# A decoder layer on eight cores: the first inputs and weights loaded in four pieces instead of two

**Trace summary.** How to read it: one execution, slowest core, us unless ns; L and a number is a source line. 1 busy time by engine, 2 the same in 40 slices (tenths; PEclk the granted TensorE clock), 3 DMA queues, 4 the chain that set the end, 5 groups by cost and what they waited for, 6 DMA issues and landing times.

```text
span 263.3 us, 2873 instructions; the slowest of 8 cores (256.3 to 263.3 us)
## 1 busy us (share of the span) xinstructions
PE 226.8 (86%) x1130; PEld 116.3 (44%) x1130; DVE 121.9 (46%) x204; ACT 62.4 (24%) x101; POOL 96.3 (37%) x124
## 2 busy tenths in 40 slices
PE   0299899999999309999999999997999999997681
PEld 0146787543567307888634633433333333331220
DVE  0658999409814699996994132005001022110005
ACT  1066137701029101330134430502002022100000
POOL 3134889999879997873104000000000000000000
PEclk9999999999888655888888888886788888999997
DMA  7999999999999985443989999999999999999941
GB/s 177 218 348 332 291 311 334 340 335 322 352 337 324 343 302 187 162 159 146 312 270 311 331 346 326 357 329 345 340 342 345 334 346 330 326 337 344 304 167 40
DMA packets 12142, 77.68 MB, mean 295 GB/s; under 512 B 1488, under 2 KB 1872, under 8 KB 3296
## 3 DMA queue, kind: packets, MB, share of 16 engines
q1 hardware_dynamic: 11520, 76.81, 88.3%
q10 hardware_dynamic: 608, 0.67, 1.0%
HBM read 77.22 MB, written 0.26 MB: 294 GB/s over the span
## 4 chain that ended last, share of the span: by engine, by line
PE 49%; POOL 26%; DMA 16%; DVE 5%; issue 3%; ACT 1%; SPq 0%; DVEq 0%
PE ps L313 29%; DMA u_room<-in_units 10%; DMA ring<-in_xT 5%; POOL tmp L671 4%; POOL tmp L674 4%; PE ps L295 4%; PE ps L296 3%; PE ps L297 3%; POOL powers L673 3%; POOL powers L672 3%; POOL powers L670 3%; POOL powers L675 2%; PE ps L288 2%; PE ps L319 2%; POOL phase_r L672 2%
## 5 line engine op out<-in xcount | busy, mean ns | idle before, releaser
L313 PE MATMUL ps<-ring,x_room 128*64 128x512 f32 x160 | 41.0, 663 | 3.8 <-DMA ring<-in_units 3.8
L295 PE MATMUL ps<-w_parts,x_parts 128*128 128x512 f32 x72 | 31.3, 434 | 12.0 <-POOL w_parts L728 10.7
L296 PE MATMUL ps<-w_parts,x_parts 128*128 128x512 f32 x72 | 30.3, 420 | 0.0
L297 PE MATMUL ps<-w_parts,x_parts 128*128 128x512 f32 x72 | 30.1, 419 | 0.0
L760 ACT ACTIVATE w_parts<-ring 128x1024 fp32r<-128x1024 f32 x19 | 20.0, 1059 | 40.3 <-PE ps L297 37.8
L313 PEld LDWEIGHTS ps<-ring,x_room 128*64 128x64 f32 x160 | 11.9, 150 | 31.3 <-issue 24.7
L1163 DVE TENSOR_SCALAR x_room<-ps,vec 128x64 f32<-128x64 f32 x16 | 4.5, 284 | 41.6 <-PE ps L288 41.2
L313 PE MATMUL ps<-ring,xo 128*64 128x512 f32 x96 | 23.5, 642 | 0.0
L295 PEld LDWEIGHTS ps<-w_parts,x_parts 128*128 128x128 f32 x72 | 14.9, 207 | 17.9 <-issue 13.3
L728 POOL TENSOR_TENSOR w_parts<-ring,w_parts 128x1024 fp32r<-128x1024 f32 x8 | 19.6, 2462 | 4.3 <-ACT w_parts L760 4.2
L1133 DVE BATCH_NORM_STATS2 small<-ps 128x6 f32<-128x512 f32 x2 | 1.4, 700 | 37.6 <-PE ps L335 25.1
(11 more groups left out here) (224 smaller groups left out, 347.7 us busy)
## 6 DMA issues: line engine op xcount, KB each, us to landing
ring<-in_units SPq DMA_DIRECT2D x53, 1024.0 KB, 16.2
x_room<-in_units SPq DMA_DIRECT2D x6, 1024.0 KB, 18.6
u_room<-in_units SPq DMA_DIRECT2D x3, 1024.0 KB, 16.7
bu_room<-in_units SPq DMA_DIRECT2D x3, 1024.0 KB, 17.1
kv_room<-in_units SPq DMA_DIRECT2D x2, 1024.0 KB, 15.0
ring<-in_xT SPq DMA_DIRECT2D x2, 512.0 KB, 9.4
ring<-in_units SPq DMA_DIRECT2D x2, 512.0 KB, 12.4
ring<-in_xT SPq DMA_DIRECT2D x1, 1024.0 KB, 16.0
```

Source lines behind the costliest of these rows:

```text
L295: pe.matmul(dst, lhs[0], rhs[0], start=start, stop=False)
L296: pe.matmul(dst, lhs[0], rhs[1], start=False, stop=False)
L297: return pe.matmul(dst, lhs[1], rhs[0], start=False, stop=stop)
L313: last = pe.matmul(ps[h * OWN:(h + 1) * OWN, b, :], rows, w[:, h * HALF:(h + 1) * HALF], start=start, stop=stop)
```

**Timings so far.**

- time, median of 3 runs: 263.75 us (262.43 to 264.29)
- profiled execution, span: 263.3 us (cores 256.3 to 263.3)
- TensorE busy: 226.8 us, 86%
- VectorE busy: 121.9 us, 46%
- GpSimd busy: 96.3 us, 37%
- ScalarE busy: 62.4 us, 24%
- DMA: 77.68 MB in 12142 packets, mean 295 GB/s
- chain that ended last: PE 49%, POOL 26%, DMA 16%, DVE 5%

**Computes.**

```python
proj = jnp.einsum("bsd,dn->bsn", x, w_in[l])
gate_pre, conv_in, u, q = jnp.split(proj, splits, axis=-1)
gates = jax.nn.sigmoid(gate_pre + b_gate[l]).reshape(bsz, s, N_BRANCH, d)
cb, cc, ch = jnp.split(conv_in, 3, axis=-1)
y_a = jnp.einsum("bsc,cd->bsd", cb * causal_dwconv(cc * ch, conv_w[l]), w_conv_out[l])
y_s = jax.nn.gelu(s5_mixer(u, ...))
glu_a, glu_b = jnp.split(jnp.einsum("bsc,cn->bsn", y_s, w_glu[l]), 2, axis=-1)
y_b = glu_a * jax.nn.sigmoid(glu_b)
y_c = memory_cross_attention(q, mem, w_kv[l], w_xattn_out[l])
merged = gates[:, :, 0] * y_a + gates[:, :, 1] * y_b + gates[:, :, 2] * y_c
x = layer_norm(ALPHA * x + jnp.einsum("bsd,de->bse", merged, w_out[l]), ln1_g[l], ln1_b[l])
hdn = jnp.square(jax.nn.relu(jnp.einsum("bsd,df->bsf", x, w_up[l]) + b_up[l]))
x = layer_norm(ALPHA * x + jnp.einsum("bsf,fd->bsd", hdn, w_down[l]) + b_down[l], ln2_g[l], ln2_b[l])
```

**Patch.** x0 and u0 are loaded in four pieces each of one contraction block (128 partitions x 512 float32, 256 KB), block by block and in turn, with a semaphore for each piece; before, it was two pieces each of two blocks (512 KB). TensorE waits for block 0 and then for block 1. ScalarE, which splits blocks 2 and 3 in one instruction for x0 and one for u0, waits for both pieces of the tensor.

```diff
-        unit_in, first_in = several("unit_in", N_PLACES), several("first_in", 4)
+        unit_in, first_in = several("unit_in", N_PLACES), several("first_in", 8)
...
             if n in (FIRST["x0"], FIRST["u0"]):
-                engine.wait_ge(first_in[n], 16)
-                engine.wait_ge(first_in[n + 2], 16)
+                for kt in range(KS):
+                    engine.wait_ge(first_in[n + 2 * kt], 16)
...
-            pe.wait_ge(first_in[0], 16)
-            pe.wait_ge(first_in[1], 16)
             for kt in range(KS // 2):
+                pe.wait_ge(first_in[2 * kt], 16)
+                pe.wait_ge(first_in[2 * kt + 1], 16)
                 x_rows = raw_kts(FIRST["x0"], S)[:, kt, :]
                 w = raw_kts(FIRST["u0"], CW)[:, kt, :]
...
-            for i in range(2):
+            for kt in range(KS):
                 for n in (FIRST["x0"], FIRST["u0"]):
-                    at = slice(i * HALF_UNIT, (i + 1) * HALF_UNIT)
+                    at = slice(kt * S, (kt + 1) * S)
                     src = xT_in[0] if n == FIRST["x0"] else units_in[0]
-                    sp.dma_start(raw_half(n, i), src[:, at]).then_inc(first_in[n + 2 * i], 16)
+                    sp.dma_start(places[PLACE[n]][:, at], src[:, at]).then_inc(first_in[n + 2 * kt], 16)
...
-            act.wait_ge(first_in[2], 16)
+            act.wait_ge(first_in[4], 16)
+            act.wait_ge(first_in[6], 16)
             copy(x0h, raw_kts(FIRST["x0"], S)[:, KS // 2:, :], s.x_hi)
-            act.wait_ge(first_in[3], 16)
+            act.wait_ge(first_in[5], 16)
+            act.wait_ge(first_in[7], 16)
             copy(u0_parts[0], raw_half(FIRST["u0"], 1), s.u0_hi)
```

**Estimate beforehand.** The prediction took one chain without TensorE, from x0's second half to GpSimd's powers and the first low half of kv, to bound the start. It summed 263.75 - 0 + 1.0 = 264.8 us, range 262.2 to 267.2.

**After the run.** Run time went up by 0.98%.

The changed kernel took 265.54 us (264.16 to 266.15, 7 runs) beside 263.75 us (262.43 to 266.19, 7 runs) for the kernel before: ratio 1.0098, 95% interval 1.0065 to 1.013. In a second comparison, of 4 runs and 13, it took 264.02 beside 261.48 us: ratio 1.0136, 1.0073 to 1.0199. It is about 1% slower. By the mean over the eight cores it is 259.82 beside 257.00 us there, 1.1%. Ratios, intervals and mean core spans are of fast runs alone, without those in which part of the cores ran long at a lower clock, while medians are of all runs.

What follows compares the result with a forecast made beforehand.

Steps and rivals of the forecast that it cites:

- TensorE's earlier start: At the kernel's start, TensorE's first matmul may leave 11.50 us by 2 to 4 us, becoming idle time; worth 0.
- The last landing moves by 1 us: At the first loads, the last landing and the start of GpSimd's powers were taken as 1 us later.
- 512 more packets: In the first loads, 2 MB go in 1,024 packets of 2 KB, not 512 of 4 KB: at most 2.5 us.
- the last block of x0 behind one more block of weights: In the first loads, x0's last block stands behind 256 KB more of weights; no separate time given.
- The reason for going down to 1 us: At the start, packets do not bound the kernel all the time, so 1 us was taken, not at most 2.5.
- The prediction's chain: At the start, x0 at 15.27 us, first weights' low part 17.79 to 20.13, VectorE's small operations, GpSimd's powers at 24.65.
- Nothing later takes the delay back or multiplies it: Behind 98 us, where TensorE waits for GpSimd's row, the 1 us of delay stays as it is.

**Why the prediction was right in direction and range, and what it missed.**

It forecast 264.8 us (range 262.2 to 267.2) and a cost of 1.0 us; 265.54 us was measured, 1.8 us more by the medians, and the averaged core spans say 2.8 us. The main cause is that the last pieces of the first inputs and weights land later, and with them one serial row of work starts later: the second half of x0 landed 2.4 us later (12.47 to 14.82 us, mean over the cores), the row that computes the decay powers on GpSimd started 3.5 us later (22.01 to 25.54), 1.2 us of it by a table load of ScalarE that the change moved behind the landing, and the kernel is longer by nearly that. With these eight loads of 2 KB rows and the table load in its old place, the mean core span was still 1.7 us longer (258.67 +- 0.19 for 256.97 +- 0.15).

**TensorE's earlier start is worth nothing: right, though its size was too large.** The prediction gave it 2 to 4 us; it was 1.3 (10.25 to 8.97 us, mean over the cores). It became idle time ahead of the weights' low part from GpSimd (L693), 3.1 us on average. And what TensorE had gained up to there it would have lost later: at about 98 us it has waited 8.9 to 13.7 us on every core for the first low half of kv (L728), at the end of GpSimd's row. The waits of core 5 in the kernel before (us in total, times, longest):

```profile
PE ps L295 <- POOL w_parts L728: 11.2, 1, 11.2
PE ps L356 <- DMA ring<-in_units: 10.7, 1, 10.7
```

And in the changed kernel:

```profile
PE ps L295 <- POOL w_parts L728: 11.5, 1, 11.5
PE ps L356 <- DMA ring<-in_units: 7.6, 1, 7.6
PE ps L295 <- POOL w_parts L693: 4.5, 1, 4.5
```

With only the first two blocks cut, TensorE also began at 8.82 us, and the kernel was not faster: 1.0027 (0.9989 to 1.0066).

**The last landing moves by 1 us: the mechanism was right, the size too small.** This is the term that was mis-sized: 2.4 to 2.6 us. The prediction named two costs, 512 more packets and the last block of x0 behind one more block of weights, and gave a price to the packets alone: "at most 2.5 us" at 80 ns for each, reduced to 1 us since the start was held not to be bound by packets all the time.

The packets first. The queue of core 5, 2 to 6 us, in the kernel before (packets, MB, share of 16 engines):

```profile
q1 hardware_dynamic: 166, 0.63, 71.7%
```

And in the changed kernel:

```profile
q1 hardware_dynamic: 242, 0.45, 54.0%
```

That is 0.63 MB in 166 packets, then 0.45 MB in 242. One core and one stretch say little, as the cores differ; over all cores and from 2 to 12 us, this queue brought 1.98 and 2.03 MB in the two profiles of before and 1.76 and 1.60 MB after, and it held the engines for the same time, 7.6 to 7.7 and 7.5 to 7.7 of the 10 us. So the busy engines moved fewer bytes: a packet of 3.8 KB took about 230 ns and one of 1.9 KB about 134 ns. From these two about 40 ns are there whatever the size, an estimate, and 512 more packets over 16 engines are 1.3 us. The size is not all: with eight loads in rows of 4 KB a packet of 3.3 KB took 237 ns, where this gives 208. The reason for going down to 1 us does not hold: together with the queue of ScalarE's small inputs the engines were busy for 9.4 of these 10 us already in the kernel before.

The order next. Six of the changed kernel's eight loads, the 1.5 MB that x0 had to wait for before, had landed at 13.1 and 13.4 us (means of the two profiles, from the landings of the single loads), and the last block of x0, which stood seventh, landed at 14.7 and 14.6. By this the order alone may be 1.3 to 1.6 us of the 2.4 to 2.6. Two other kernels fit: with eight loads in rows of 4 KB, and with blocks 2 and 3 in one load each, x0 again waited for 1.5 MB, and it landed 0.7 us later than before. But no run changed the order alone, and in the run with one wait for both blocks the sixth load landed at 12.5 and the seventh at 14.7. That more than the order counts shows in the last weights, which wait for the same 2 MB in both kernels: they landed at 15.0 and 14.5 us before and at 17.0 and 16.8 after.

SyncE's issues of loads stall from the fourth on. That this starves the engines is not shown: from 2 to 6 us both queues together kept them busy for 96% and 92% before the change and for 86% and 87% after, which leaves 0.2 to 0.4 us for it, an estimate.

**A term was missing: ScalarE's table load.** The two waits in place of one ahead of ScalarE's copy of x0 moved the load of the function table, 1.28 us, from 3 us, where ScalarE was idle, to 14.8 us, behind the landing and on the path. A second wait for a semaphore already met, in the kernel before, did the same (table load at 11.94 us on average, ratio 1.0048, 1.0006 to 1.009). With both blocks on one semaphore, so one wait, the changed kernel had the table load at 3.08 us again and the powers at 24.16 for 25.54. With the changed kernel's loads it was 10.72 us from the landing to the powers with the table load late and 9.42 us with it early: all of the 1.28 us. Beside the kernel before it shows as 0.5 to 1.2 us, since on some cores of that kernel VectorE was held up by another input and not by x0.

The Trainium skill, "ScalarE: Activation LUTs", section "Step-by-step: what each stage is for", says that the compiler places the load right before the activation that needs it. The trace agrees, and shows how this meets waits. Of the two waits one became an instruction of its own, and it is the one written second, for block 3 of x0 (line 778 of the changed kernel, core 1: an instruction that only waits, its duration in ns and its first and last start in us):

```profile
L778 ACTq EVENT_SEMAPHORE  x1: 17/17/17, 14.7 to 14.7; - x1
```

The table load stands behind it, at 14.74 us, though block 2 of x0 had landed at 10.4 us on this core; the wait written first, for block 2, stayed with the copy. With a single wait there is no such instruction, and the table load runs at 3 us. No run had the two waits in the other order.

The Trainium skill, "ScalarE: Activation LUTs", section "What ACT_TABLE_LOAD costs", gives about 1283 ns and 1380 ns more for a drain at every switch of the set. The 1.28 us agree; the drain was not seen: the copy began within 0.02 us of the table load's end (14.74 + 1.28, copy at 16.04), and so did the sine behind the next table load (20.16 us). The measurement decides: 1.28 us is what the load can cost here.

**What starts GpSimd's row: the landing of x0, not that of the weights.** The prediction's chain went over the low part of the first weights. With one wait the last weights landed 0.7 to 4.0 us after x0, depending on the core, and the powers began 9.4 to 9.5 us after the landing of x0 on all eight.

**Nothing later takes the delay back or multiplies it: right within the error.** From the start of the powers to the first low half of kv it was 71.0 to 71.8 us on every core of all eight profiles. 3.1 us at the powers were 3.2 at the first low half of kv and 2.8 +- 0.35 in the mean span (257.00 to 259.82, on one chip). Smaller delays did much the same. With eight loads in rows of 4 KB, with the first two blocks alone in pieces, with the table load alone late, and with the changed loads and one wait, the low half of kv began 0.4, 0.6, 0.5 and 2.0 us late and the mean span was 0.4, 0.3, 1.0 and 1.7 us longer (+- 0.2, the third +- 0.5). The first ratio of the slowest cores, 1.0098, is 2.6 us of 263.75.

**The page of the slowest core was taken for the kernel.** The chain was read on core 1, where x0 landed at 15.27 us; the mean of the eight cores was 12.47. On core 1 the powers start only 0.8 us later after the change, on core 3 5.1 us (21.75 to 26.83). A forecast of when the first data land has to be made from all cores.

**What to carry to other kernels.**

Cutting first loads finer helps only the engine that waits for the first piece. Here that engine was not on the path; the row of work on the path waited for the last piece of x0, which came 2.4 us later with loads of 256 KB in rows of 2 KB, and with another block of weights ahead of it. Price the order as well as the packets: what stands ahead of the piece that the path waits for. When a wait is split in two ahead of ScalarE's first activation, look where the table load went: let both pieces count up one semaphore, so that one wait is left. Judge the start of a kernel by the stage times of all cores; the slowest core of one profile may move the other way.

**What was not expected of the hardware.**

- SyncE issued three loads at about 0.42 us each, then stalled: the fourth took 0.71 to 1.37 us and the fifth 0.48 to 4.17 us after the change, so that the last of eight was issued at 4.7 to 8.9 us and not at 2.1.
- The first loads are scattered: within one profile of the kernel before, x0 landed between 11.15 and 15.29 us on the eight cores, though each loads the same number of bytes.
- Small packets were only a little dearer per byte: from 9 to 12 us a packet of 1.9 KB held an engine for 107 ns and one of 3.8 KB for 195 ns (means over the cores), 56 and 51 ns per KB; from 2 to 12 us it was 72 and 61 ns per KB.
- An operation of VectorE on 128x16 elements, 0.17 us with GpSimd idle, took 2.23 us while GpSimd's 128x1024 operation ran, on core 1 before (17.93 us, beside GpSimd's from 17.79 to 20.13). One operation of VectorE's row is stretched so on every core, 2.2 to 2.3 us, early or late in the row; that may be why the powers do not feel when the weights land.
